# Sending expert results to their tokens in fp32r, and forming the tokens' rounding rest on VectorE

## The diff under test

The matrix that brings results to tokens becomes zero-one, in fp32r. The weight is applied when a result leaves PSUM: ScalarE writes the fp32r rounding of weight times result, VectorE then writes the fp32r rest, for all eight groups, and the product runs once with each part. A slot's weight is the sum over its row of the turned weighted matrix. At the head of the channel part, VectorE forms the tokens' rest straight from PSUM, ahead of its wait for the ranks; GpSimd's subtraction and ScalarE's second copy are gone, and the filler products after the ranks go from 14 to 8.

```diff
-                keep_warm(14)
+                keep_warm(8)
...
                 for g in range(8):
                     j, half = g // 2, g % 2
                     if g >= 4:
-                        kept = s.made_kept_too if half else s.made_kept
-                        pe.wait_ge(*kept.at(j - 1))
+                        pe.wait_ge(*s.made_kept.at(g - 3))
+                        pe.wait_ge(*s.made_rest_kept.at(g - 3))
...
-                        if c == 0:
-                            pe.wait_ge(*s.made_kept.at(j + 1))
-                            pe.wait_ge(*s.made_kept_too.at(j + 1))
-                        last = mm(ps[:, c // 2, (c % 2) * T:(c % 2 + 1) * T], made_n[:, j, c * P:(c + 1) * P],
-                                  spread[:, j, :], start=j == 0, stop=j == 3)
+                        if c in (0, DC // 2):
+                            pe.wait_ge(*s.made_kept.at(2 * j + 2))
+                            pe.wait_ge(*s.made_rest_kept.at(2 * j + 2))
+                        for part in (made_rounded, made_rest):
+                            last = mm(ps[:, c // 2, (c % 2) * T:(c % 2 + 1) * T], part[:, j, c * P:(c + 1) * P],
+                                      spread[:, j, :], start=j == 0 and part is made_rounded,
+                                      stop=j == 3 and part is made_rest)
...
-                for g in range(4):
-
-                    pool.wait_ge(*s.hn_kept.at(g + 1))
-                    part = slice((g % 2) * 512, (g % 2 + 1) * 512)
-                    pool.tensor_tensor(hn_rest[:, g // 2, part], hn[:, g // 2, part], hn_rounded[:, g // 2, part],
-                                       ALU.subtract).then_inc(s.hn_rest_ready.sem, 1)
...
-                    nc.scalar.copy(hn_rounded[:, g // 2, part], ps[:, g, :])
-                    nc.scalar.copy(hn[:, g // 2, part], ps[:, g, :]).then_inc(s.hn_kept.sem, 1)
+                    nc.scalar.copy(hn_rounded[:, g // 2, part], ps[:, g, :]).then_inc(s.hn_kept.sem, 1)
...
-                for j in range(4):
-                    act.wait_ge(*s.made_turned.at(2 * j + 1))
-                    nc.scalar.copy(made_n[:, j, 0:512], ps[:, 4 + 2 * j % 4, :]).then_inc(s.made_kept.sem, 1)
+                act.wait_ge(*s.spread_kept.at(1))
+                for g in range(8):
+                    act.wait_ge(*s.made_turned.at(g + 1))
+                    j, half = g // 2, g % 2
+                    activate(made_rounded[:, j, half * 512:(half + 1) * 512], ps[:, 4 + g % 4, :], ACT.Copy,
+                             scale=slot_weight[:, j:j + 1]).then_inc(s.made_kept.sem, 1)
...
                 tt(gap, top_b, top_a, ALU.subtract).then_inc(s.gap_ready.sem, 1)
+                for g in range(4):
+                    dve.wait_ge(*s.hn_kept.at(g + 1))
+                    part = slice((g % 2) * 512, (g % 2 + 1) * 512)
+                    tt(hn_rest[:, g // 2, part], ps[:, g, :], hn_rounded[:, g // 2, part],
+                       ALU.subtract).then_inc(s.hn_rest_ready.sem, 1)
...
-                    v.tensor_copy(spread.rearrange("p j t -> p (j t)"),
-                                  ps[:, 6:8, :].rearrange("p b n -> p (b n)")).then_inc(s.spread_kept.sem, 1)
+                    turned_weights = ps[:, 6:8, :].rearrange("p b (j t) -> p (b j) t", t=T)
+                    mark(ts(spread, turned_weights, 0.0, None, ALU.is_gt))
+                    do(red(slot_weight, turned_weights, AX.X, ALU.add))
+                    v.tensor_scalar(slot_weight, slot_weight, 0.0, None, ALU.max).then_inc(s.spread_kept.sem, 1)
...
-                for j in range(4):
-                    dve.wait_ge(*s.made_turned.at(2 * j + 2))
-                    v.tensor_copy(made_n[:, j, 512:D], ps[:, 5 + 2 * j % 4, :]).then_inc(s.made_kept_too.sem, 1)
+                for g in range(8):
+                    dve.wait_ge(*s.made_kept.at(g + 1))
+                    j, half = g // 2, g % 2
+                    stt(out=made_rest[:, j, half * 512:(half + 1) * 512], in0=ps[:, 4 + g % 4, :],
+                        scalar=slot_weight[:, j:j + 1], in1=made_rounded[:, j, half * 512:(half + 1) * 512],
+                        op0=ALU.mult, op1=ALU.subtract).then_inc(s.made_rest_kept.sem, 1)
```

More of the change, by code:

```diff
@@ L246, in trunk_kernel @@
         rowmax, rowsum, rowinv = st[:, 44:60], st[:, 60:76], st[:, 76:92]
-        hn = ex("made")[:, TC * D:2 * TC * D].rearrange("p (t d) -> p t d", t=TC)
         hT_flat = hT[:, :, :].rearrange("p c t -> p (c t)")
@@ L252, in trunk_kernel @@
         weighted = hT_flat[:, 2 * DC * BLK:].rearrange("p (t s) -> p t s", t=TC)
-        spread = ex("spread").rearrange("p (j t) -> p j t", t=T)
         sorted_x = ex("sorted").rearrange("p (c s) -> p c s", c=DC)
         made = ex("made").rearrange("p (c s) -> p c s", c=DC)
-        made_n = ex("sorted")[:, 0:4 * D].rearrange("p (j d) -> p j d", d=D)
         partial_first = mix("gates")[:, DC * T:].rearrange("p (i n) -> p i n", i=4)
@@ L271, in trunk_kernel @@
             "p (t s) -> p t s", t=TC)
+        made_rounded = same_memory("made_rounded", arena_at + 4 * EX["sorted"][0], 4 * D).rearrange("p (j d) -> p j d", d=D)
+        made_rest = same_memory("made_rest", arena_at, 4 * D).rearrange("p (j d) -> p j d", d=D)
+        assert 4 * D <= EXP
+        spread = same_memory("spread", arena_at + 4 * EX["spread"][0], 4 * T).rearrange("p (j t) -> p j t", t=T)
         act_g = std[:, 0:FC * BLK].rearrange("p (f s) -> p f s", f=FC)
@@ L279, in trunk_kernel @@
                     ("count", NE), ("start", NE), ("place", TC * NE), ("slot_a", TC), ("slot_b", TC),
-                    ("weight_a", TC), ("weight_b", TC)))
+                    ("weight_a", TC), ("weight_b", TC), ("slot_weight", 4)))
         assert end_small <= 520
@@ L293, in trunk_kernel @@
         slot_a, slot_b = small_tile("slot_a"), small_tile("slot_b")
+        slot_weight = small_tile("slot_weight")
         weight_a, weight_b = small_tile("weight_a"), small_tile("weight_b")
@@ L353, in trunk_kernel @@
             sorted_done=DC, sorted_kept=DC, weighted_ready=TC, spread_turned=1, spread_kept=1, tail_zero=1,
-            gate_up_used=NE, expert_used=NE, made_turned=8, made_kept=4, made_kept_too=4, final_done=4)
+            gate_up_used=NE, expert_used=NE, made_turned=8, made_kept=8, made_rest_kept=8, final_done=4)
         OWN = ("item_used", "ada_used", "pe_ada_used", "mod_summed", "x_ready", "block_kept", "xe_ready", "gate_up_kept",
@@ L1515, in _ @@
                 dve.wait_ge(*s.sorted_kept.at(DC))
+                steps_before = n_step.n
                 with dve.If(big == 0):
@@ L1529, in _ @@
                         step(e, e % 2, ahead=e < NE - 2)
+                n_step.n = steps_before
                 with dve.Else():
```

## The program it belongs to

```python
def hierarchical_moe(h, w_group, b_group, w_router, b_router, w_gate, w_up, w_down):
    t = h.reshape(B * L, D)                       # 256 x 1024
    g_logits = t @ w_group + b_group
    g_prob = softmax(g_logits); g_sel = argmax(g_logits)
    e_logits = (t @ w_router + b_router).reshape(T, N_GROUPS, EXPERTS_PER_GROUP)
    e_in = e_logits of the chosen group
    top_v, top_i = lax.top_k(e_in, 2)
    combine = one_hot(expert_id, N_EXPERTS) * (p_group * softmax(top_v))[..., None], summed over the two
    for e in range(N_EXPERTS):
        hid = silu(t @ w_gate[e]) * (t @ w_up[e])
        y = y + combine[:, e:e + 1] * (hid @ w_down[e])
    return y
```

## The kernel as it stood

| what | value |
|---|---|
| time of the profiled execution / its span | 1041.78 / 1040.0 us |
| busy PE, DVE, ACT, POOL | 89%, 47%, 21%, 2% |
| granted TensorE clock, mean | 0.961 |
| expert loops, from the first gate product to the last output turn | 284 to 506 and 786 to 1008 us |
| issues of the weight queue on the chain of waits | 401 to 470 and 896 to 972 us |
| first transposes of `made`, then the product with `spread` (L866) | 513.7 and 525.2 us; 1012.4 and 1020.4 us |
| TensorE idle ahead of those transposes, and once more after the first few | 7.5 and 5.0 us; 4.8 and 1.7 us |
| one copy of `made_n`, 128x512: ScalarE, VectorE | 0.58, 0.69 us |
| four routing operations of VectorE at 262.2, 263.7, 264.7 and 266.1 us | 1.17, 0.93, 1.19, 0.93 us |
| VectorE, from the first operation after the rank products to the end of the second `sorter` half | 269.57 to 273.77 us |
| `spread` leaving PSUM (L1492), 128x1024, in the first expert | 1.22 us, ends 285.97 us |

### One profiled run, no edit

How to read it: one execution, slowest core, us unless ns; L and a number is a source line. 1 busy time by engine, 2 the same in 40 slices (tenths; PEclk the granted TensorE clock), 3 DMA queues, 4 the chain that set the end, 5 groups by cost and what they waited for, 6 DMA issues and landing times.

```text
span 1040.0 us, 14690 instructions
## 1 busy us (share of the span) xinstructions
PE 928.3 (89%) x6032; PEld 645.2 (62%) x6032; DVE 487.4 (47%) x1053; ACT 220.5 (21%) x427; POOL 19.6 (2%) x28
## 2 busy tenths in 40 slices
PE   4799999998799999888499999999979999988868
PEld 3558888877755555444294887887865555444437
DVE  2668899798711111111038869979182111111102
ACT  2002332201412221211121223230041222221121
POOL 1000100000100000000000001000020000000000
PEclk9699999999899999999799998999989999999998
DMA  9999522689589999999934954244845999999931
GB/s 279 386 387 384 180 85 97 224 298 416 216 340 416 415 416 417 415 418 414 387 111 154 340 178 142 83 162 173 340 175 221 414 416 416 417 415 417 416 147 41
DMA packets 85831, 305.91 MB, mean 294 GB/s; under 512 B 4240, under 2 KB 6912, under 8 KB 69376
## 3 DMA queue, kind: packets, MB, share of 16 engines
q1 hardware_dynamic: 85344, 304.44, 74.7%
q0 software_dynamic: 416, 0.46, 0.6%
HBM read 303.84 MB, written 1.05 MB: 293 GB/s over the span
## 4 chain that ended last, share of the span: by engine, by line
PE 63%; SPq 13%; DVE 9%; DMA 9%; issue 3%; ACT 3%; DVEq 0%; ACTq 0%
PE ps L534 16%; PE ps L775 14%; DMA space<-in_w_up 7%; PE ps L790 7%; PE ps L528 5%; PE ps L478 5%; SPq L447 5%; DVE space L1162 4%; SPq L449 4%; SPq L453 3%; PE ps L689 3%; PE ps L866 3%; PE ps L715 2%; PE ps L469 2%; DMA space<-in_w_ada 2%
## 5 line engine op out<-in xcount | busy, mean ns | idle before, releaser
L775 PE MATMUL ps<-space,hT 128*64 128x256 f32 x2048 | 235.1, 382 | 30.0 <-DMA space<-in_w_up 27.5
L775 PEld LDWEIGHTS ps<-space,hT 128*64 128x64 f32 x2048 | 142.2, 137 | 106.5 <-DMA space<-in_w_up 33.6
L534 PE MATMUL ps<-hT,space 128*128 128x256 f32 x768 | 170.3, 383 | 0.0
L534 PEld LDWEIGHTS ps<-hT,space 128*128 128x128 f32 x768 | 146.3, 192 | 23.2 <-issue 3.3
L478 PEld LDWEIGHTS ps<-const,space 128*128 128x128 f32 (+1 forms) x564 | 66.3, 151 | 115.0 <-issue 103.4
L478 PE MATMUL ps<-const,space 128*128 128x128 f32 (+1 forms) x564 | 100.2, 303 | 35.4 <-issue 19.1
L1506 DVE COPY space<-ps 128x256 f32<-128x256 f32 x64 | 27.2, 424 | 212.4 <-PE ps L775 212.4
L790 PE MATMUL ps<-space,rstd 128*64 128x512 f32 x512 | 123.9, 604 | 0.0
L1162 DVE SCALAR_TENSOR_TENSOR space<-space,silu_c 128x512 f32<-128x512 f32 x132 | 99.2, 752 | 4.7
L1051 ACT COPY space<-ps 128x512 f32 x64 | 37.7, 589 | 299.5 <-PE ps L478 299.5
L1306 DVE SCALAR_TENSOR_TENSOR space<-space,taps 128x256 f32<-128x256 f32 x232 | 92.3, 477 | 0.0
(11 more groups left out here) (173 smaller groups left out, 749.3 us busy)
## 6 DMA issues: line engine op xcount, KB each, us to landing
space<-in_w_gate SPq DMA_DIRECT2D x64, 1024.0 KB, 19.9
space<-in_w_up SPq DMA_DIRECT2D x64, 1024.0 KB, 21.7
space<-in_w_down SPq DMA_DIRECT2D x64, 1024.0 KB, 19.8
space<-in_w_ada SPq DMA_DIRECT2D x24, 2048.0 KB, 14.8
space<-in_w_in SPq DMA_DIRECT2D x14, 2048.0 KB, 17.8
space<-in_w_out SPq DMA_DIRECT2D x4, 2048.0 KB, 8.0
space<-in_w_attn_out SPq DMA_DIRECT2D x2, 2048.0 KB, 7.8
space<-in_w_conv_out SPq DMA_DIRECT2D x2, 2048.0 KB, 8.7
```

Of the source, the lines that this page charges most:

```text
L534: last = mm(ps[:, bank + n // 2, (n % 2) * T:(n % 2 + 1) * T], wt[:, c, n * P:(n + 1) * P], hT[:, c, :], start=c == 0, stop=c == DC - 1)
L775: last = mm(ps[g * BLK:(g + 1) * BLK, 0, 0:FE], xe[:, buffer, c, :], gate_up_of(slot)[:, g, c, :], start=c == 0, stop=c == DC - 1)
```

## Measured

The edit saved 1.7% of the run time.

The changed kernel takes 1026.55 us (median of four runs, 1026.23 to 1027.27), the kernel before 1042.83 us (median of four, 1042.06 to 1047.52): a ratio of 0.9833, 95% interval 0.9811 to 0.9855. That is 16.3 us faster, where 9.6 us were forecast. The profiled execution spans 1024.4 us against 1040.0, so 15.6 us are to be found in the traces.

What follows compares the result with a forecast made beforehand. The chain of waits through the sort product and the product with spread was taken as the path, expert loops ending on the weight stream; 1042.2 - 8 - 1.6 = 1032.6 us, 8 times in 10 between 1028 and 1037.5.

Steps and rivals of the forecast that it cites:

- the product with the zero-one matrix: End of each layer: replacing the f32 product with spread by fp32r products nets 4.0 us a layer, 8 us in all.
- an fp32r product of 256 columns: Product with spread: estimated 107 + 35 = 142 ns each, 64 of them 9.1 us against 13.81 us, saving 4.7 us.
- the hand-over from ScalarE: End of layer: ScalarE then VectorE work on each group, 0.58 and 0.75 us; last group ready later, 0.7 us lost.
- a slow start of the sort: Routing: TensorE idles some 3 us between 8 fillers and the sort; 0.9 us a layer charged for the clock.
- The routing: Subtraction moved from GpSimd to VectorE: 1.7 us a layer saved, net 0.8 us a layer, 1.6 us in all.
- The forecast's way to a slower kernel: Idle after fillers leaves the whole sort at the lower clock, 8 us more a layer, 1047 us; chance of slower 0.03.
- The premise that GpSimd's subtraction held VectorE up: Routing: during GpSimd's subtraction an operation took 1.17 us instead of 0.23; four such lost 3.3 us, which comes back.
- The stream: Expert loops end on the weight stream; refills await the first gate product, so time saved before a loop moves it whole.

## Review

### Why the prediction was wrong, and what was right in it

The change made the kernel 16.3 us faster (ratio 0.9833, interval 0.9811 to 0.9855); 9.6 us were forecast, in a range whose lower end was 1028 us.

**The main cause: the product with the zero-one matrix, as forecast.** The forecast was that two fp32r products with a zero-one matrix take less time than one f32 product with the weighted matrix `spread`. With the end of the layer changed alone, and the routing and the 14 filler products as before (fillers are products whose results nobody reads, there to keep TensorE's clock up), the two ends were 4.6 and 4.1 us shorter, 8.7 us in all; the forecast said 8. Within it, two terms were off in opposite directions. The forecast put an fp32r product of 256 columns at 142 ns, as 107 ns for the columns plus a fixed 35 ns; the timeline of the changed kernel has one every 120 ns at the full clock:

```profile
524.02 0.28 PE L869 MATMUL ps<-spread,made_rounded 128*128 128x256 f32 x1
...
524.14 0.28 PE L869 MATMUL ps<-spread,made_rest 128*128 128x256 f32 x1
```

64 of these are 7.7 us, 6.1 us under the old 13.8. And the hand-over from ScalarE, which writes the rounding, to VectorE, which writes the rest, costs more than the 0.7 us given: ScalarE took 0.69 us for a group where 0.58 was reckoned (VectorE's 0.76 us were as reckoned), and in layer 1 the product runs from 1009.27 to 1018.83 us, 9.6 us, 1.9 us of it not its own pace. The first groups are multiplied while ScalarE and VectorE still form the last ones.

```profile
1010.30 0.35 PE L869 MATMUL ps<-spread,made_rounded 128*128 128x256 f32 x1 [0.31 <-DVE made_rest L1559]
...
1011.62 0.36 PE L869 MATMUL ps<-spread,made_rounded 128*128 128x256 f32 x1 [0.85 <-DVE made_rest L1559]
```

**The step that failed: the dropped fillers were priced at the sort alone.** The prediction charged the six fillers fewer in each routing only with a slow start of the sort. It gave no term to TensorE's idle time around the transposes that turn `made`, the experts' results, at the end of the layer, though the profile before the change showed it (7.5 and 5.0 us in layer 0, 4.8 and 1.7 us in layer 1). In fact the dropped fillers move where TensorE comes to a second stop among these transposes, some 240 us later. Each filler is two records, and before the change the stop of layer 0 came 2 records into the transposes and lasted 5.0 us; with 8 fillers it came 14 records in and lasted 2.6 us. It ended at the same moment, 5.7 and 5.9 us after the first transpose, with 12 records fewer left to do at the lower clock. In layer 1 it disappeared. With 8 fillers instead of 14 as the only edit to the old kernel the ends of the layers shrank by 1.8 and 2.8 us; with 14 instead of 8 as the only edit to the changed kernel they grew by 1.8 and 2.3 us; with the six fillers put in another place of the list, ahead of the ranks, the long ends were back though the routing was unchanged; with 2 fillers the stop came after 25 records and had shrunk to 0.24 us. That is 4.1 to 4.6 us (1.8 and 1.8 in layer 0, 2.8 and 2.3 in layer 1), most of the 6 us by which the difference of the spans, 15.6 us, exceeds the forecast; 0.7 us each come from the ends' copies and product and from the routing, and 0.5 us from the first stretch, which the change does not touch.

The Trainium skill, "Runtime: NRT & Kernel Launch", section "Instruction fetch mechanics", says that each engine's sequencer fetches its instructions by its own DMA queue in blocks of 256, and that a taken branch breaks the sequential fetching. The traces agree: both stops follow the jump out of the expert branch, the second moves with the number of instructions ahead of it, and the DMA packets of the traces show the fetches, on a queue of kind "instruction", 16 KB each. In layer 0 of the kernel before one starts at 511.1 us and takes 1.05 us, and the transposes begin 1.6 us after its end; the next starts at 517.0 us, takes 1.05 us, and the transposes go on 1.4 us after its end. In all eight kernels and both layers the first stop ends 1.5 to 1.6 us after such a transfer, and every second stop that is there 1.3 to 1.6 us after the next one.

This also shows why the second stop ends at the same moment wherever it begins: in layer 0 the second transfer starts 3.3 to 3.4 us after the first transpose in all eight kernels, in layer 1 0.6 to 0.7 us after it. In layer 0 the weight stream still keeps the DMA engines busy (DMA share 1.0 in both stops, 0.01 and less in layer 1), and the stops last longer (7.5 and 5.0 us, against 4.8 and 1.7 us). No run took the transfers away or the weight stream off, so that TensorE waits for them, and that the stream delays them, rests on this timing; that the length of the list sets the place of the stop was shown by the edits.

**The routing: right, and sized a little low.** Forecast: 1.7 us saved in each layer, 0.9 us given back to a slow sort. In the traces the sort starts 2.6 us sooner after the second norm in layer 0 (18.76 instead of 21.31 us) and takes 1.5 us longer; the net is 1.0 and 1.3 us a layer where 0.8 was forecast. With the routing changed alone and 14 fillers kept, the sort stayed at the full clock and the routings were 2.4 and 2.6 us shorter, 1036.94 us in all. So 2.4 to 2.6 us were saved and 1.4 us of them given back, both more than forecast. The clock was read rightly as the thing at stake. The forecast's way to a slower kernel, a whole sort at the lower clock, did not come about: in layer 0 its first 3.5 us were at 1.2 GHz, in layer 1 some 3 us of it after a faster start.

The premise that GpSimd's subtraction held VectorE up is borne out. Beside it four operations took 0.93 to 1.19 us, without it 0.22 or 0.23 us. The Trainium skill, "SBUF — State Buffer", section "SBUF: two separate sides", says that a VectorE operation with two SBUF inputs and a GpSimd operation that reads SBUF take a shared pair of ports as an exclusive lock, each for its whole instruction. The trace agrees: the four slow operations all read two tensors from SBUF, while the reductions between them, with one input, kept their 0.22 us.

**The stream.** The forecast that time won ahead of an expert loop moves the whole loop held: both loops of the changed kernel kept their 218.7 to 218.8 us.

### What to carry to other kernels

An f32 product with a matrix of zeros and ones can be two fp32r products, if the weight is applied where the other operand leaves PSUM anyway; here the products' own pace came to 7.7 us instead of 13.8, less some 2 us for forming two parts one after the other. Where a kernel branches, look for idle time put down to "issue" behind the jump, lay the "instruction" transfers of the DMA view beside it, and count the records between the jump and each stop: any edit to the same engine's list, fillers too, can move a stop on or off the critical path far from where it was made. So run an edit's pieces alone, and compare stretches between marks rather than whole times.

### What the runs showed of the hardware that was not expected

- The place of TensorE's second stop follows the number of instructions in its list: in layer 0, 2 and 14 records into the transposes with 14 and 8 fillers, with the old and the new end alike, and 25 with 2 fillers. Its end stays 5.7 to 6.0 us after the first transpose in layer 0, wherever it begins, and 1.3 to 1.6 us after a 16 KB transfer of the "instruction" queue.
- 128x256 fp32r products follow each other every 120 ns at 2.4 GHz, 13 ns over 256 cycles, although the 512-column ones of the sort took 31 to 39 ns over 512 cycles. At 1.2 GHz (0.50 to 0.51 granted) they come every 0.21 to 0.22 us:

```profile
522.28 0.41 PE L869 MATMUL ps<-spread,made_rounded 128*128 128x256 f32 x1
...
522.50 0.41 PE L869 MATMUL ps<-spread,made_rest 128*128 128x256 f32 x1
```

- The idle time ahead of the sort does not alone decide its clock. In layer 0 of the changed kernel the granted clock rose to 1.0 a microsecond before the fillers ended, stayed there through 2.4 us of idle time and was 0.5 for the first 3.5 us of the sort. In layer 0 of the old kernel with 8 fillers the gap was 1.45 us, and the sort ran at 1.0. In layer 1 of that kernel the gap was only 0.67 us, but the clock had not risen in the fillers at all, and the sort's first 3 us ran at 0.50. With six more fillers ahead of the rank products of the changed kernel the clock was, in layer 0, 1.0 through a gap of 3.91 us and fell only after the sort's first microsecond.
